# Near tokens first: one order of loads, norms and projections for the first stage of a hybrid attention and mLSTM layer

## The edit

- Tokens are kept as two tensors. The near 640 columns are loaded first; the far 384 are loaded after the stream has got to slice 2 of modulation block 3. The load of the small columns is issued by the SyncE queue, ahead of the tokens.
- Squares, sums and `rstd` are taken for the near tokens first, and for the far ones later (with four sums on TensorE between MV products).
- A near slice is multiplied by `rstd` before the gain is known; ScalarE then applies gain and shift while it rounds, and VectorE does the same in a second copy (`h_now`) from which it takes the low part.
- The far slices are scaled, rounded and lowered after all near ones; their low part moves from GpSimd to VectorE, as do the low parts of the odd weight slices up to index 9. GpSimd does nothing in this stage.
- TensorE does the first four steps of all five near tiles, then the rest, and the far gate products behind the near tiles.
- The ring of high and low slices has 10 places and not 9; the room comes from small scan tiles that now share memory with tiles used later.
- The low parts of the MK weights are taken in the middle of the gate arithmetic, and not behind it. Modulation block 8 moves in the stream from behind block 7 to behind the four blocks MK to AQ, and its sums and columns with it.

```diff
-S, S_MIX, S_END = 9, 10, 14
+S, S_MIX, S_END = 10, 10, 14
...
+    weights(4 * IN_N)
     mod(8)
-    weights(4 * IN_N)
...
-def early_on_pool(i):
-    return i % 2 == 1 and i < GATE_N + KT
...
+        x_far = space[:, 0:KT * FAR].rearrange("p (k n) -> p k n", k=KT)
+        x_near = space[:, KT * FAR:KT * TOK].rearrange("p (k n) -> p k n", k=KT)
...
+            sp.dma_start(cols[:, :], io["cols"]).then_inc(cols_in, 16)
             for j in range(4):
-                sp.dma_start(xT[:, 2 * j:2 * j + 2, :], io["xT"][:, 2 * j:2 * j + 2, :]).then_inc(x_in[j], 16)
+                sp.dma_start(x_near[:, 2 * j:2 * j + 2, :], io["xT"][:, 2 * j:2 * j + 2, 0:NEAR]).then_inc(near_in[j], 16)
+            w.load(sp, PLACE["m", 3, 2] + 1)
+            for j in range(4):
+                sp.dma_start(x_far[:, 2 * j:2 * j + 2, :], io["xT"][:, 2 * j:2 * j + 2, NEAR:]).then_inc(far_in[j], 16)
             w.load(sp, PLACE["m", MOD_BLOCKS - 1, KT - 1] + 1)
...
-            def low_far(k):
-                pool.wait_ge(far_shifted, k + 1)
-                pool.tensor_tensor(h_far[:, k, 1, :], xT[:, k, NEAR:], h_far[:, k, 0, :].bitcast(F32), ALU.subtract).then_inc(h_lo_far, 1)
-            w.pool(pool, range(6))
-            for k in range(KT):
-                low_far(k)
-                w.pool(pool, {5: [7], 7: [9]}.get(k, []))
...
-                for c in range(2):
-                    at = slice(c * BLK, (c + 1) * BLK)
+                for at in (slice(0, BLK), slice(BLK, NEAR)):
                     mm = pe.matmul(two[:, at], ones[:, :], sq_sum[j % 2][:, at], start=(j == 0), stop=(j == KT // 2 - 1))
...
+            def gates_near(k):
+                if k % 4 == 0:
+                    w.wait_low(pe, k // 4)
+                pe.wait_ge(h_lo_near, k + 1)
+                gate_product(rows[:, 0:BLK], slice(0, BLK), k, h_near, k == 0, k == KT - 1)
+                gate_product(rows[:, BLK:NEAR], slice(BLK, NEAR), k, h_near, k == 0, False)
+            def gates_far(k):
+                pe.wait_ge(h_lo_far, k + 1)
+                mm = gate_product(rows[:, NEAR:TOK], slice(0, FAR), k, h_far, False, k == KT - 1)
+                if k % 4 == 3:
+                    mm.then_inc(w.released, 1)
+            def far_sums():
+                pe.wait_ge(mod_read, 4)
+                for j in range(KT // 2):
+                    pe.wait_ge(far_added, j + 1)
+                    mm = pe.matmul(spare[:, 0:FAR], ones[:, :], far_sum[j], start=(j == 0), stop=(j == KT // 2 - 1))
+                mm.then_inc(far_summed, 1)
...
-            mod_slices(3, range(3))
+            row_at = {(0, 2): [0], (0, 4): [1], (1, 1): [2], (1, 3): [3], (1, 4): [4], (2, 0): [5], (2, 2): [6], (2, 3): [7]}
             for k in first:
-                gates([k])
-                for t in range(3):
+                gates_near(k)
+                for t in range(NT):
                     token_tile(MV, t, kv_bank(t), False, [k])
-                if k == 0:
-                    mod_slices(3, range(3, 5))
-                if k == 1:
-                    mod_slices(3, range(5, KT))
+                    mod_slices(3, row_at.get((k, t), []))
+                if k == 2:
                     mod_columns(2, 3)
-            for t in range(3, KV_BANKS):
-                token_tile(MV, t, kv_bank(t), False, first)
-            gates(rest)
-            for t in range(KV_BANKS):
+            for k in rest:
+                gates_near(k)
+                mm = token_tile(MV, 0, kv_bank(0), False, [k])
+                if k < KT - 1:
+                    token_tile(MV, 1, kv_bank(1), False, [k])
+            mm.then_inc(kv_done, 1)
+            token_tile(MV, 1, kv_bank(1), False, [KT - 1]).then_inc(kv_done, 1)
+            far_sums()
+            for t in range(2, NT):
                 token_tile(MV, t, kv_bank(t), False, rest).then_inc(kv_done, 1)
-            kv_block(MV, KV_BANKS)
+            pe.wait_ge(kv_read, 1)
+            for k in range(KT):
+                gates_far(k)
+                mm = token_tile(MV, NT, kv_bank(NT), False, [k])
+            mm.then_inc(kv_done, 1)
+            kv_block(MV, NT + 1)
...
+            act.preload_act_table_set(LOG_AND_EXP)
             for k in range(KT):
-                act.wait_ge(x_in[k // 2], 16)
+                act.wait_ge(near_in[k // 2], 16)
                 if k >= 2:
                     act.wait_ge(added, k // 2)
-                act.activation(sq[k % 2], xT[:, k, :], ACT.Square).then_inc(squared, 1)
-            def mod_row_out(b):
-                act.wait_ge(w.mod_taken, (mod_turn(b) + 1) * KT)
-                act.activation(mod_rows[mod_turn(b)], mod_row_bank(b), ACT.Copy).then_inc(mod_row, 1)
-            act.wait_ge(summed, KT // 2)
-            link.wait(act.activation(rstd, two[:, :], ACT.Ln, scale=1.0 / D, bias=keep["eps"][:, 0:1]))
-            act.activation(rstd, rstd, ACT.Exp, scale=-0.5).then_inc(rstd_done, 1)
-            mod_row_out(1)
-            w.act(act, range(6))
-            def high_h(k):
-                act.wait_ge(scaled, k + 1)
-                shift = modc[:, mod_at(SH1, k):mod_at(SH1, k) + 1]
-                act.activation(h_near[:, k, 0, :], xT[:, k, 0:NEAR], ACT.Identity, bias=shift).then_inc(h_hi, 1)
-                far = xT[:, k, NEAR:]
-                act.activation(h_far[:, k, 0, :], far, ACT.Identity, bias=shift).then_inc(h_hi, 1)
-                act.wait_ge(h_hi, 2 * k + 2)
-                act.activation(far, far, ACT.Identity, bias=shift).then_inc(far_shifted, 1)
-            for k in range(KT // 2):
-                high_h(k)
-            mod_row_out(3)
-            for k in range(KT // 2, KT):
-                high_h(k)
-                w.act(act, [k + 2])
-            for to, name in ((li, "mask_i"), (lf, "mask_f"), (mats[:, :], "mats"), (cos[:, :, :, :], "cos"), (sin[:, :, :, :], "sin"), (keep["pick"][:, :, :], "pick")):
-                act.dma_start(to, io[name]).then_inc(small_in, 16)
+                act.activation(sq[k % 2][:, 0:NEAR], x_near[:, k, :], ACT.Square).then_inc(squared, 1)
...
+            w.act(act, range(2))
+            def shift_of(k):
+                return modc[:, mod_at(SH1, k):mod_at(SH1, k) + 1]
+            def high_near(k):
+                act.wait_ge(normed, k + 1)
+                act.wait_ge(gained, k // 4 + 1)
+                act.activation(h_near[:, k, 0, :], x_near[:, k, :], ACT.Identity, bias=shift_of(k), scale=gain[:, k:k + 1]).then_inc(h_hi, 1)
+            def high_far(k):
+                act.wait_ge(scaled, k + 1)
+                act.activation(h_far[:, k, 0, :], x_far[:, k, :], ACT.Identity, bias=shift_of(k)).then_inc(far_hi, 1)
+            for k in range(KT // 2):
+                high_near(k)
+                if k < 2:
+                    w.act(act, range(2 + 2 * k, 4 + 2 * k))
+            mod_row_out(3)
+            w.act(act, range(6, 7))
+            for k in range(KT // 2, KT):
+                high_near(k)
+                if k < KT - 1:
+                    w.act(act, [k + 3])
+                j = k - KT // 2
+                act.wait_ge(far_in[j], 16)
+                if j:
+                    act.wait_ge(far_added, j)
+                for a in range(2):
+                    act.activation(far_sq[a], x_far[:, 2 * j + a, :], ACT.Square).then_inc(far_squared, 1)
             take_v(0)
+            act.wait_ge(far_summed, 1)
+            link.wait(act.activation(rstd[:, NEAR:], spare[:, 0:FAR], ACT.Ln, scale=1.0 / D, bias=keep["eps"][:, 0:1]))
+            act.activation(rstd[:, NEAR:], rstd[:, NEAR:], ACT.Exp, scale=-0.5).then_inc(far_rstd, 1)
+            act.wait_ge(h_lo_near, KT)
+            for to, name in ((li, "mask_i"), (lf, "mask_f"), (mats[:, :], "mats"), (cos[:, :, :, :], "cos"), (sin[:, :, :, :], "sin"), (keep["pick"][:, :, :], "pick")):
+                act.dma_start(to, io[name]).then_inc(small_in, 16)
             take_v(1)
+            for k in range(KT):
+                high_far(k)
+                if k in (2, 4, 6):
+                    take_v(k // 2 + 1)
             act.wait_ge(soft_in, 1)
             link.wait(act.activation(row_tmp, row_tmp, ACT.Exp, scale=-1.0))
             act.activation(row_tmp, row_tmp, ACT.Ln, bias=1.0).then_inc(soft_out, 1)
-            take_v(2)
-            take_v(3)
+            w.act(act, block_of(MK)[:GATE_N])
+            take_v(5)
+            take_v(6)
...
+            def norm(k):
+                dve.tensor_tensor(x_near[:, k, :], x_near[:, k, :], rstd[:, 0:NEAR], ALU.mult).then_inc(normed, 1)
...
+            def low_near(k):
+                dve.wait_ge(normed, k + 1)
+                dve.tensor_scalar(h_now[k % 2], x_near[:, k, :], gain[:, k:k + 1], shift_of(k), ALU.mult, ALU.add).then_inc(shifted, 1)
+                dve.wait_ge(shifted, k + 1)
+                dve.wait_ge(h_hi, k + 1)
+                dve.tensor_tensor(h_near[:, k, 1, :], h_now[k % 2], h_near[:, k, 0, :].bitcast(F32), ALU.subtract).then_inc(h_lo_near, 1)
+            def scale_far(k):
```

(175 more changed lines are left out.)

38 lines of the change are left out of this document (19 added, 19 removed).

## What the kernel has to compute

```python
sh1, sc1, g1, sh2, sc2, g2 = adaln(cvec, w_mod, b_mod)   # silu(c) @ w_mod + b_mod, w_mod is 1024 x 6144
h = rmsnorm(x, norm1_g) * (1 + sc1) + sh1
aq, ak, av, mq, mk, mv, mo, gt = split(h @ w_in)          # seven blocks of 512 columns, 16 gate columns
# A: 8-head neighbourhood attention of aq, ak, av; B: 4-head bidirectional mLSTM of mq, mk, mv and gates gt
x = x + g1 * (concat(o_att, o_ml) @ w_out)
h = rmsnorm(x, norm2_g) * (1 + sc2) + sh2
x = x + g2 * conv_ffn(h, w_up, conv_w, conv_b, w_down)    # d_ff 2816
```

## Baseline

| what | value |
|---|---|
| time, three runs | 494.68, 496.57, 513.39 us; median 496.57 |
| profiled execution | 492.23 us, span of its slowest core (core 2) 490.4 us |
| spans of the 8 cores | 485.0 to 490.4 us |
| PE busy | 456.5 us (93%) |
| DVE busy | 359.2 us (73%) |
| ACT busy | 230.1 us (47%) |
| POOL busy | 66.2 us (14%) |
| DMA | 92.85 MB, mean 189 GB/s |

### One profiled run, no edit

One profiled execution on the slowest core, in us unless ns is written; L12 is line 12 of the kernel. 1 busy time (PEld: TensorE's weight loads), 2 busy tenths in 40 slices (PEclk: granted clock), 3 DMA queues, 4 the chain that ended last, 5 costly groups with the idle time before them and its releaser, 6 DMA issues. The chain is left out here.

```text
span 490.4 us, 7401 instructions; the slowest of 8 cores (485.0 to 490.4 us)
## 1 busy us (share of the span) xinstructions
PE 456.5 (93%) x2741; PEld 382.8 (78%) x2741; DVE 359.2 (73%) x638; ACT 230.1 (47%) x387; POOL 66.2 (14%) x74
## 2 busy tenths in 40 slices
PE   0878999999999999999989989978799999999997
PEld 0314588887888998888868846758799999999997
DVE  1439798685898975667249985653887999999862
ACT  2536271434004764251032335545477768687740
POOL 0006142000000101121063102320000011110000
PEclk9987999999999999999999997999989999999999
DMA  8988838704465893336079234426947677678601
GB/s 227 323 272 264 254 126 245 251 0 173 128 216 171 266 332 132 94 116 221 0 179 188 100 122 132 145 53 210 313 168 290 231 288 268 249 267 267 239 1 51
DMA packets 26355, 92.85 MB, mean 189 GB/s; under 512 B 3012, under 2 KB 3908, under 8 KB 25808
## 3 DMA queue, kind: packets, MB, share of 16 engines
q1 hardware_dynamic: 25440, 90.41, 56.6%
q10 hardware_dynamic: 720, 1.45, 1.0%
q0 software_dynamic: 160, 0.52, 0.3%
HBM read 90.41 MB, written 1.96 MB: 188 GB/s over the span
## 5 line engine op out<-in xcount | busy, mean ns | idle before, releaser
L860 DVE SCALAR_TENSOR_TENSOR pj_mod_acc<-raw_slices,keep_csilu,pj_mod_acc 128x512 f32<-128x512 f32 x70 | 53.1, 759 | 12.7 <-DMA raw_slices<-in_stream 5.9
L313 PE MATMUL fi_acc<-fi_h,late_high_slices 128*128 128x296 f32 x192 | 51.4, 351 | 2.4 <-DVE fi_h L1858 2.4
L310 PE MATMUL fi_acc<-fi_h,late_low_slices 128*128 128x148 f32 x192 | 44.1, 237 | 0.0
L275 DVE TENSOR_TENSOR low_slices<-raw_slices,high_slices 128x512 fp32r<-128x512 f32 x53 | 35.1, 708 | 7.7 <-ACT high_slices L269 7.5
L313 PEld LDWEIGHTS fi_acc<-fi_h,late_high_slices 128*128 128x128 f32 x192 | 37.2, 194 | 2.7 <-DVE fi_h L1858 2.7
L269 ACT ACTIVATE high_slices<-raw_slices 128x512 fp32r<-128x512 f32 x58 | 34.6, 628 | 8.0 <-PE pj_unit L313 3.3
L310 PEld LDWEIGHTS fi_acc<-fi_h,late_low_slices 128*128 128x128 f32 x192 | 37.2, 196 | 0.0
L304 DVE TENSOR_TENSOR late_low_slices<-raw_slices,late_high_slices 128x1024 fp32r<-128x1024 f32 x25 | 30.1, 1220 | 7.9 <-ACT late_high_slices L297 7.5
L313 PE MATMUL fi_acc<-fi_g,late_high_slices 128*128 128x296 f32 x120 | 30.3, 341 | 0.0
L297 ACT ACTIVATE late_high_slices<-raw_slices 128x1024 fp32r<-128x1024 f32 x25 | 26.0, 1050 | 4.9 <-PE fi_acc L313 4.9
L310 PE MATMUL fi_acc<-fi_g,late_low_slices 128*128 128x148 f32 x120 | 27.6, 232 | 0.0
(11 more groups left out here) (311 smaller groups left out, 1256.1 us busy)
## 6 DMA issues: line engine op xcount, KB each, us to landing
raw_slices<-in_stream SPq DMA_DIRECT2D x116, 512.0 KB, 6.2
more_raw_slices<-in_stream SPq DMA_DIRECT2D x35, 512.0 KB, 6.6
tokens<-in_xT SPq DMA_DIRECT2D x4, 1024.0 KB, 12.8
mx_bias<-in_bias SPq DMA_DIRECT2D x8, 384.0 KB, 3.5
fi_x<-in_x_own SPq DMA_DIRECT2D x1, 592.0 KB, 5.7
mx_state<-in_start SPq DMA_DIRECT2D x1, 516.0 KB, 4.3
out_new_state<-mx_state SPq DMA_DIRECT2D x1, 516.0 KB
out_new_v<-values SPq DMA_DIRECT2D x1, 512.0 KB
```

The costliest lines, as they stand in the source:

```text
L275: return eng.tensor_tensor(lo, self.raw_at(PLACE["w", i]), hi.bitcast(F32), ALU.subtract)
L310: low = lambda: pe.matmul(out[:, 0:n], a[1], b[:, 0, :], start=False, stop=False)
L313: mm = pe.matmul(out, a[0], b, start=first, stop=last)
L860: dve.scalar_tensor_tensor(out=to, in0=raw, scalar=csilu[:, k:k + 1], in1=to, op0=ALU.mult, op1=ALU.add).then_inc(w.mod_used, 1)
```

## Forecast, written ahead of the run

It took the kernel as a slow start plus a chain of TensorE products, almost gapless from about 61 us. Terms: 10.6 + 2 - 2 - 1 = 9.6, about 11 us with GpSimd out of VectorE's way: 485.5 us, range 479 to 493.

## Timing with the edit

Run time went up by 1.0%.

The changed kernel took 1.010 times the time of the kernel before (95% interval 1.005 to 1.014): 500.5 and 500.9 us against 494.1 to 496.6 us in the comparable runs. The runs above 510 us on either side had a die at a lower clock; such runs are left out of every ratio and median here. So the change costs some 5 us where a gain of 11 was forecast.

What follows compares the result with a forecast made beforehand.

Steps and rivals of the forecast that it cites:

- priced at about nothing: Modulation block 8 taken out of the MK stretch: forecast to change the time by about nothing.
- The first product comes 10.6 us earlier: Start of the kernel: first gate product on TensorE forecast 10.6 us earlier than 45.93 us, near 35 us.
- the smaller load: Far 384 columns (1.57 MB) no longer loaded ahead of modulation blocks 0 and 1: 5.4 us at 290 GB/s.
- a hole before the last slices of block 1: Near sums of squares end early enough to empty the ring as it fills, removing a 2.2 us hole.
- what stands between the gain and the first product: Normed near slices and no block 3 slices in front: 6.4 us shrink to about 3, saving 3 us.
- And so the end comes earlier by that: TensorE runs almost without a gap from about 61 us, so the 10.6 us counted fully in the forecast sum.
- The thin stretch gives another 2 us: TensorE up to 59 to 61 us: five near tiles, not three, to work on while blocks 2 and 3 arrive; 2 us gained.
- The far sums cost 2 us: Four far sums added on TensorE among the products: 2 us, by the four that took 1.98.
- One microsecond of new waits, on VectorE between 60 and 110 us: VectorE takes over GpSimd's work where already 17.6 of 20 us busy: 1 us of new waits allowed.
- A little for GpSimd no longer in VectorE's way: GpSimd no longer hindering VectorE: a little extra, taking the gain from 9.6 to about 11 us.
- its sum of 9.6 us: Total of the forecast's main terms: 10.6 + 2 - 2 - 1 = 9.6 us gained.

## Looking back

### Why the prediction was wrong

**The main cause.** The change is slower because of modulation block 8, which the forecast priced at about nothing. Its sums (6.4 us of VectorE) now stand ahead of the AK sums, and its columns behind the third AK tile. VectorE has to wait 3.2 us for them before it may go on to block 9, the low parts of the AV weights come late, and TensorE stands idle for 3.06 us at the first AV product, on every core. With that gap the granted clock falls to its lower level, 1.2 GHz, for 3.4 or 6.8 us, which costs another 2.3 us on the mean of the cores, and the additional set of columns costs about 0.6 us. The AK and AV stages together grow by 6.1 us. Two runs show it from both sides. The kernel before, with block 8 alone moved (and the columns of block 9 a little later behind it), took 1.010 times the time before (1.006 to 1.014), as much as the whole change (1.010). The changed kernel with the columns of block 8 formed one tile earlier took 1.000 (0.994 to 1.006), and its AK and AV stages take 63.0 us, 62.4 before.

**"The first product comes 10.6 us earlier": right as a date, by luck in its parts.** It came 10.0 us earlier (44.1 to 34.1 us, median of the cores). The forecast took 7.6 us of it from what stands ahead of the gain, 5.4 for the smaller load and 2.2 for a hole before the last slices of block 1, and 3 us from what stands between the gain and the first product. Measured, the row products of block 1 began 3.6 us earlier (24.1 to 20.5) and ended 4.0 us earlier (33.1 to 29.1), so the hole gave 0.4 us, and the gain began 5.1 us earlier (36.9 to 31.8). Between it and the first product 2.3 us pass and not 7.2, which is 4.9 us saved. The term ahead of the gain was too large and the one behind it too small, and they happen to cancel. Most of those 4.9 us are work that was moved behind the first product: with three row products of block 3 put back ahead of it, 8.4 us pass there.

**"And so the end comes earlier by that": this step failed even without block 8.** When TensorE had done all MV products only 2.8 us were left. The date of the first product isn't the date at which TensorE starts to work. Before it the old kernel had already made three row products of block 3, and the new one makes them behind it. The old kernel also had lost 4.2 us to the half clock before its first product, the new one 1.7, but in the MV stage that is turned around: 2.0 us, nearly all at a granted clock of 0.81, and 3.2 us at 0.5. With the loss taken off each core, the start was 7.2 us earlier (39.7 to 32.5 us) and the MV stage 6.4 us longer (63.86 to 70.23). Two more single runs of the changed kernel, both with the columns of block 8 a tile earlier, show what those 6.4 us are. With the three row products put back ahead, the first product came 5.6 us later, the MV stage was 3.3 us shorter with the clock taken off, and MK began at 108.1 us as without them. With three of the four far sums left out the stage was 1.9 us shorter, by which the four cost about 2.6 us, an estimate. That is 5.9 of the 6.4 us. The remaining 0.5 us isn't accounted for, and a little more than that, since the old kernel had gaps there that the new one doesn't have (0.7 to 1.0 us on each core ahead of the columns of blocks 2 and 3, and 0.4 to 1.1 us ahead of MK on four cores). It fits the token tiles that no longer follow each other without a row product between them, which is only argued; and in the other profile with the old order of this stage (block 8 alone moved) the stage took 64.6 us with the clock taken off, 0.8 us more than here, so these figures are no finer than that.

**"The thin stretch gives another 2 us": there was none.** The forecast read a hole out of the late columns of blocks 2 and 3. In the old kernel TensorE was at work through that stretch, with one gap of 0.7 to 1.0 us on each core ahead of these columns.

**"The far sums cost 2 us": too low, at about 2.6.** With three of the four left out, MK began 1.4 us earlier, and the stage was 1.9 us shorter with the clock taken off. The forecast took its 2 us from a row of four records that lasted 1.98 us. Those four records belong to a single sum over 1024 columns; that four sums over 384 columns cost nearly as much is a coincidence.

**"One microsecond of new waits, on VectorE between 60 and 110 us": the wrong place.** VectorE took over GpSimd's work there without any loss: TensorE had no gap over 0.05 us from the first product to MK on any core, and VectorE was less busy than before (12.9 of 20 us for 15.3 between 80 and 100 us, slowest core of each). The new wait came 100 us later, in a stage to which the forecast gave no look, since the diff moves only one block there.

**"A little for GpSimd no longer in VectorE's way": there was little room for it.** The forecast let its sum of 9.6 us grow to 11 by this, 1.4 us for which it gave no row. VectorE's operations did get shorter: the first operation of a block's sum took 1.29 us beside a GpSimd operation in the old kernel (core 5, at 44.2 us) and 0.48 us in the new one. But from its first product to MK the old TensorE had waited for VectorE only in the gaps named above, 0.7 us on four cores and 1.2 to 1.9 us on the others. These gaps are gone in the new kernel; whether it is GpSimd's silence that closed them isn't shown.

**The clock.** Over the whole run the lowered clock took 10.6 us before (2.6 of them at 0.81) and 13.9 after, both the mean of the cores, so 3.3 of the 4.8 us by which the median core ends later are clock; with each core's loss taken off, the median core ends 1.4 us later (478.8 for 477.4). 2.3 us belong to the gap at AV: 15 of the 16 cores with this gap (both kernels that have it) show a half-clock period there, and none of the 32 cores without it (the kernel before, and three variants of the changed kernel with the columns of block 8 a tile earlier). The Trainium skill, TensorE: Matmul & The Clock Gate, section "HAM oscillation — how this bites in real kernels", says that idle gaps between bursts of matmuls put the clock down and that the next burst starts cold; the trace agrees on core 5, with the granted clock at 0.50 for the first matmuls behind the gap. On the other cores that show it the lower level begins between 1.0 us before the end of the gap and 1.4 us behind it. Why the kernel before stood at 0.81 for 5 to 15 us in its MV stage, and no other profile did, isn't shown.

The rest is open. In the mixing stage TensorE's instructions and gaps are the same in both kernels (83.1 us each, with the half clock taken off), but the half clock took 4.7 us after and 2.8 before. In single profiles of the other kernels it took 4.2 (block 8 alone moved), 3.4, 4.5 and 3.4 us (the three with early columns), and 0 to 10.2 us by core. Whether the gap at AV adds to it can't be told from that. For the same reason, what the near-first order is worth by itself isn't resolved by the time: with early columns mixing begins 2.5 us earlier than before and the median core ends 1.3 us earlier, but the slowest core sets the time, and the ratio is 1.000 with 0.6% to either side.

### What to carry to other kernels

An earlier first product is a gain only as far as the work behind it stays the same: count what the engine had already done by then, what moved behind it, and compare the date at which the stage ends. A small block moved to another stage has to be read as a chain in that stage: its sums, the wait for its result, and what stands behind that wait in the same queue (here the low parts that TensorE needs next). Where a queue waits for a result of another engine, issue that result a tile earlier, which gave the whole loss back here; to put the waiting operation behind the urgent ones may do the same, but wasn't tried.

### What the runs showed of the hardware

- A gap of 3.06 us on TensorE, in the middle of a stretch without any other, came with a half clock of 3.4 or 6.8 us on 15 of 16 cores, so it cost up to 3.4 us more than its own length. On core 5 the lower level had begun before the gap was over: the stretch 209 to 212 us has a mean clock of 0.92, the two behind it 0.50. Two matmuls of 512 columns start 0.43 us apart there, and 0.23 us apart at full clock. The four cores with 6.8 us are the ones on which the lower level began earliest, 0.7 to 1.0 us before the gap was over.
- In the kernel before, TensorE was busy without a gap from 88 to 102 us on core 5 at a granted clock of 0.81. Matmuls of 512 columns start 0.26 us apart there; 0.23 us at full clock, divided by 0.81, would be 0.28. So the loss that is worked out from the granted clock is somewhat too high for that stretch.
- The loss to the half clock differs between the cores of one execution: 3.4 to 22.9 us in the kernel with early columns, whose cores spanned 479.6 to 497.2 us with the same program. With each core's loss taken off, the median core of all six kernels lies between 473.4 (the one that leaves out three sums) and 480.4 us (block 8 alone moved).
